# Other column groups, and aligned rows of the convolved input, in a recurrent layer's matmuls

## The diff under test

The projections of X0 and X1 are cut at 512, 1024 and 1280 columns instead of 428, 854 and 1280, the gates at 512, 1024 and 1284 instead of 428, 856 and 1284. The last group of a projection is now the context alone, so its copy out of PSUM is one instruction instead of two. x_hi and x_lo get rows of 1312 columns (5248 bytes instead of 5136) and start on a multiple of 128 bytes; only the first 1284 columns are written and read.

```diff
-GROUPS = [(0, 428), (428, 854), (854, 1280)]
+GROUPS = [(0, 512), (512, LAT), (LAT, TOK)]
...
-QGROUPS = [(0, 428), (428, 856), (856, QCOLS)]
+QGROUPS = [(0, 512), (512, LAT), (LAT, QCOLS)]
+XCOLS = 1312
...
-    xhi, xlo = m("x_hi", [P, 2, QCOLS], F32R), m("x_lo", [P, 2, QCOLS], F32R)
+    m.at = (m.at + P - 1) // P * P
+    xhi, xlo = m("x_hi", [P, 2, XCOLS], F32R), m("x_lo", [P, 2, XCOLS], F32R)
...
-                nc.scalar.activation(xhi[:, mm, :], xc[:, mm, :], ACT.Copy).then_inc(xhi_done, 1)
+                nc.scalar.activation(xhi[:, mm, 0:QCOLS], xc[:, mm, :], ACT.Copy).then_inc(xhi_done, 1)
...
-                nc.vector.tensor_tensor(xlo[:, mm, :], xc[:, mm, :], xhi[:, mm, :].bitcast(F32),
+                nc.vector.tensor_tensor(xlo[:, mm, 0:QCOLS], xc[:, mm, :], xhi[:, mm, 0:QCOLS].bitcast(F32),
                                         ALU.subtract).then_inc(xlo_done, 1)
```

## What the kernel has to compute

```python
def _rglru_coeffs(xs, w_ra, b_ra, w_ri, b_ri, lam):
    xb = xs.reshape(bsz, L, N_BLK, BLK)                     # 8 blocks of 256
    def blockdiag(w, bias):
        return jnp.einsum("blnk,dnkm->dblnm", xb, w).reshape(N_DIR, bsz, L, W_RNN) + bias[:, None, None, :]
    r = jax.nn.sigmoid(blockdiag(w_ra, b_ra))
    i = jax.nn.sigmoid(blockdiag(w_ri, b_ri))
    log_a = LRU_C * r * jax.nn.log_sigmoid(lam)[:, None, None, :]
    a = jnp.exp(log_a)
    b = jnp.sqrt(-jnp.expm1(2.0 * log_a)) * i * xs[None]
    return a, b

def _odd_mixer(...):
    z = u_lat @ w_in                                         # 1024 -> 4096: x half and gate half
    zc = u_ctx @ w_in[:, :W_RNN]
    x_l = _dwconv(z[..., :W_RNN], conv_w, left) + conv_b     # 4 taps
    x_c = _dwconv(zc, conv_w, left) + conv_b
    # coefficients and scans in both directions: context first, then latents from its last state
    y_lat = (y_l * jax.nn.silu(z[..., W_RNN:])) @ w_out
```

## Where the time went without the edit

| | |
|---|---|
| median of 3 runs | 2332.14 us (2328.21 to 2332.7) |
| profiled execution | 2330.06 us, span 2328.3 us |
| TensorE matmul (PE) busy | 2248.5 us (97%) |
| weight load (PEld) busy | 1958.6 us (84%) |
| VectorE (DVE) busy | 1511.3 us (65%) |
| ScalarE (ACT) busy | 1167.5 us (50%) |
| GpSimd (POOL) busy | 484.9 us (21%) |
| mean granted TensorE clock | 0.99 of full |

### Its profile

How to read it: one execution, slowest core, us unless ns; L and a number is a source line. 1 busy time by engine, 2 the same in 40 slices (tenths; PEclk the granted TensorE clock), 3 DMA queues, 4 the chain that set the end, 5 groups by cost and what they waited for, 6 DMA issues and landing times. The chain is left out here.

```text
span 2328.3 us, 33600 instructions
## 1 busy us (share of the span) xinstructions
PE 2248.5 (97%) x11996; PEld 1958.6 (84%) x11996; DVE 1511.3 (65%) x2407; ACT 1167.5 (50%) x1711; POOL 484.9 (21%) x287
## 2 busy tenths in 40 slices
PE   6999999999999999999997999799999999999998
PEld 4788888888888888888885888699999999998787
DVE  4576575765757657577577437648667766776755
ACT  4534544345344453444434324347876777678311
POOL 0232231322313223223230300021122112220000
PEclk9999999999999999999998999899999999999999
DMA  7111221112122112122115656201111111113521
GB/s 292 37 55 52 66 62 65 54 52 66 50 69 63 52 57 58 34 80 64 62 28 205 181 152 180 88 28 55 54 55 55 55 46 64 55 55 127 208 82 63
DMA packets 145223, 187.47 MB, mean 81 GB/s; under 512 B 50360, under 2 KB 108856, under 8 KB 142008
## 3 DMA queue, kind: packets, MB, share of 16 engines
q1 hardware_dynamic: 137592, 166.67, 22.3%
q10 hardware_dynamic: 7488, 18.88, 2.2%
HBM read 155.62 MB, written 29.88 MB: 80 GB/s over the span
## 5 line engine op out<-in xcount | busy, mean ns | idle before, releaser
L956 PE MATMUL ps<-u_hi,w_hi 128*128 128x512 f32 (+1 forms) x1464 | 533.7, 365 | 0.0
L956 PE MATMUL ps<-u_hi,w_lo 128*128 128x512 f32 (+1 forms) x1464 | 519.1, 355 | 0.0
L956 PE MATMUL ps<-u_lo,w_hi 128*128 128x512 f32 (+1 forms) x1464 | 517.8, 354 | 0.0
L956 PEld LDWEIGHTS ps<-u_hi,w_lo 128*128 128x128 f32 x1464 | 276.2, 189 | 40.1
L956 PEld LDWEIGHTS ps<-u_lo,w_hi 128*128 128x128 f32 x1464 | 277.0, 189 | 35.0
L956 PEld LDWEIGHTS ps<-u_hi,w_hi 128*128 128x128 f32 x1464 | 276.5, 189 | 35.1
L2163 PE MATMUL ps<-u_hi,o_w_hi 128*128 128x426 f32 (+2 forms) x640 | 238.2, 372 | 9.4 <-POOL o_w_lo L1738 9.4
L571 ACT ACTIVATE probs<-probs,neg_max 128x640 f32<-128x640 f32 (+1 forms) x160 | 122.8, 768 | 245.4 <-DVE neg_max L772 245.4
L2163 PE MATMUL ps<-u_hi,o_w_lo 128*128 128x426 f32 (+2 forms) x640 | 237.8, 372 | 0.0
L2163 PE MATMUL ps<-u_lo,o_w_hi 128*128 128x426 f32 (+2 forms) x640 | 237.7, 371 | 0.0
L1738 POOL TENSOR_TENSOR o_w_lo<-o_w_raw,o_w_hi 128x1024 fp32r<-128x1024 f32 x48 | 134.5, 2801 | 476.1 <-ACT o_w_hi L1757 476.1
(11 more groups left out here) (221 smaller groups left out, 4601.7 us busy)
## 6 DMA issues: line engine op xcount, KB each, us to landing
w_stage<-in_w_even SPq DMA_DIRECT2D x63, 512.0 KB, 3.5
o_w_raw<-in_w_odd SPq DMA_DIRECT2D x48, 512.0 KB, 3.5
ada_piece<-in_w_ada SPq DMA_DIRECT2D x20, 1024.0 KB, 5.4
y_tile<-y_scratch SPq DMA_DIRECT2D x40, 512.0 KB, 5.2
wout_raw<-in_w_out SPq DMA_DIRECT2D x8, 1024.0 KB, 10.1
y_scratch<-h_backward SPq DMA_DIRECT2D x16, 512.0 KB, 2.6
final_w_raw<-in_w_out SPq DMA_DIRECT2D x8, 1024.0 KB, 10.7
final_y_raw<-y_scratch SPq DMA_DIRECT2D x15, 512.0 KB, 4.3
```

The lines of the kernel that those rows point to most:

```text
L956: last = nc.tensor.matmul(ps[:, bank(j, g), 0:t - f], w[:, slot, c * P:(c + 1) * P], x[:, c, f:t], start=(c == 0 and n == 0), stop=(c == K ...
```

## Measured

The edit hardly moved the run time (+0.37%).

The changed kernel took 2339.79 us (median of 7 runs, 2336.95 to 2341.31) against 2331.58 us for the kernel before (median of 7). The ratio is 1.0037, 95% interval 1.0025 to 1.0049: slower by 8.2 us. The profiled execution has a span of 2339.5 us.

What follows compares the result with a forecast made beforehand. Two nearly equal paths, TensorE's work and one through ScalarE and VectorE, were taken to bound each recurrent block. Gains of 0.35 us a block and a little at the first, about 3 us, gave 2329.2 us, range 2324.0 to 2333.5.

Steps and rivals of the forecast that it cites:

- the path through ScalarE and VectorE: Recurrent block, up to x_lo: nearly as long as TensorE's own work; ScalarE gapless from about 1650; same 1284 columns.
- TensorE's saving: Recurrent blocks: of 5 to 8 us in all, most should not reach the end; 0.35 us a block would.
- TensorE's own saving: Recurrent block: projection about 13.83 us, 0.2 less; eight gate sets about 0.03 to 0.05 us less each.
- The prediction's sum: TensorE in the eight recurrent blocks: 0.6 to 1.0 us saved a block, 5 to 8 us in all.
- The way to the other side: GpSimd's weight splits move against VectorE's scans, binding path 0.5 us a block longer, net; 2336 us; slower 0.14.
- the 0.2 us by which it moved ScalarE: Last gate group of a block, 260 columns instead of 428: lets ScalarE finish about 0.2 us earlier.

## Looking back

### Why the prediction was wrong

The main cause: the projections' new groups start GpSimd's split of the weights for the next block's gate inputs Z0 ahead of VectorE's last product of the block (the one that ScalarE's square root waits for), where it had started behind it, and the two do not run at once. The product goes from 1.50 to 3.7 us in all seven blocks that have a next one; net of what the same meetings had cost before, VectorE's path gets 1.62 us a block longer. With GpSimd's split held behind the product, and every group of the change left as it is, the kernel took 2329.24 us beside 2329.90 for the kernel before (ratio 0.9998, 0.9988 to 1.0007), where the change alone took 2339.79 beside 2331.58.

- **That the path through ScalarE and VectorE keeps its length, since it works on the same 1284 columns,** is the step that failed. Their instructions are the same, but VectorE's durations depend on what GpSimd does meanwhile. From the product's start to the start of the convolution, VectorE went from 1690.92 to 1701.08 before and from 1693.63 to 1705.41 after: 10.16 and 11.78 us. Term by term: the product +2.19 (1.50 to 3.69), the next product -0.78 (2.28 to 1.50), the long scan -1.95 (4.30 to 2.35), the copy of 20 columns +2.16 (0.14 to 2.30), together +1.62. Before, the first split had lain mostly under the 1.34 us in which VectorE waits for ScalarE's root anyway, and cost 0.78; the second cost about the same in both kernels, 1.95 and 2.16.
- **That TensorE's saving would mostly not reach the end** held in direction. What reached VectorE's last product was 0.22 us a block, where the prediction had 0.35. With the gates' groups and the aligned rows alone, where the order held by itself, a block took 78.10 us against 78.26 before, 0.16 us less, and the ratio was 0.9992 (0.9983 to 1.0002), an interval that still holds no gain at all. The ratio of 0.9998 with the split held measures it less well, since the hold itself costs VectorE 0.32 us a block (10.48 against 10.16 us).
- **TensorE's own saving** was right for the projections and wrong for the gates. With the split held, 72 projection matmuls took 13.80 us against 14.02, close to the 13.83 worked out from the spacing at 512 and 256 columns. Thirty-six gate matmuls (two sets) took 7.00 us before and 7.00 to 7.02 in that run: at 512 columns the gates' matmuls begin 0.233 us apart in the changed kernel (1680.65 to 1683.45, twelve of them), not 0.227 as most of a projection's, so the 0.03 to 0.05 us a set that the prediction booked were not there. Aligning the rows showed no gain here; it was not run alone. The prediction's sum was also off at its upper end: twice 0.2 us and eight times 0.03 to 0.05 are 0.64 to 0.8 us a block, about 5 to 6.4 us in all, not up to 1.0 and 8.
- **The gain made the loss.** From the block's first gates, ScalarE's weight rounding, which releases the split, ended 0.36 us earlier than before (1693.50 - 1634.78 = 58.72 against 1690.93 - 1631.85 = 59.08), and VectorE's product was ready 0.22 us earlier (58.85 against 59.07). The margin had been 0.08 us. With the projections' groups alone the split won by 0.10 us and the kernel took 2338.93 us; with the gates' groups and the aligned rows alone it lost by 0.09 us and the kernel took 2328.02 us.
- **The sum.** A block is 1.62 - 0.22 = 1.40 us longer, seven times 9.8 us. The recurrent layer's part up to the first block's last product was 1.7 us shorter in the profile: its first VectorE instruction came 3.02 us later than before (1509.64 against 1506.62, a difference that arises in the first layer, which the change leaves as it was), that product only 1.33 us later. 9.8 - 1.7 = 8.1 us, and the medians differ by 8.2. The two profiled spans differ by 11.2 us, these 3.0 included.
- **TensorE's new waits for its PSUM banks,** 8.6 us, look like the cause and are an effect: the copies stand behind the square root that waits for the late product. With the split held and the same groups they are gone.
- **The way to the other side** was named as GpSimd's splits moving against VectorE's scans, at 0.5 us a block and 2336 us, with a chance of 0.14 for slower. The two engines were right, the partner was not: the long scan got 1.95 us shorter, and what got longer were a product and a copy. The size was low, at 0.5 us a block against 1.40. The chance was low too: the trace of the kernel before showed the 0.08 us between the two starts and a split of 3.68 us where others took 2.4 to 3.1, and the prediction did not read them against the 0.2 us by which it moved ScalarE.

The Trainium skill, page SBUF — State Buffer, section "SBUF: two separate sides", says that VectorE and GpSimd share one pair of ports as an exclusive lock, which whoever starts first keeps for its whole instruction, for VectorE operations in a two-port mode, or with two operands in SBUF against a GpSimd operation that reads SBUF. The traces agree: a product of 1.50 us takes 3.69 us behind a split of 2.40, a split takes 3.68 us behind a product, and a copy of 20 columns takes 2.30. Which of the two kinds the copy is, no run here shows.

### What to carry to other kernels

Before speeding up one engine, list the pairs of VectorE and GpSimd instructions on the path whose starts lie closer together than the change moves either: here 0.08 us of margin against a shift of 0.4 us on one side and 0.22 on the other. An instruction that takes 1.50 us in one place and 2.3 or 3.7 in another with the same shape is a sign of such a meeting. An order that a tie decides should be fixed by a wait or by the order of issue, and a fix has to be timed by itself: holding GpSimd's split behind the product gained 8.9 us in the changed kernel and cost 4 us in the kernel before, since there it moved the next meeting.

### What the hardware showed that was not expected

- 0.04 to 0.13 us between two starts decided whether VectorE's product took 1.50 or 3.7 us, and the same way in all seven blocks of each profiled execution: 0.05 to 0.10 us before with the product first, 0.04 to 0.08 after with the split first, 0.10 to 0.13 with the projections' groups alone.
- After TensorE had stood idle for 2.11 us, its granted clock was 0.67 in the next 1.6 us and 0.50 (1.2 GHz) in the 2 us after, and 24 matmuls took 6.3 us instead of 4.7. In the changed kernel idle times of 0.40 and 0.97 us in the same part of a block left the clock at 1.00. The slow clock makes about 1.6 of the 3.5 us a block that the kernel before lost with a 0.14 us copy moved ahead of the product (25 us in all).
- A 512-column matmul came every 0.233 us with x_hi and x_lo on aligned rows, against 0.227 in most of a projection. The first twelve projection matmuls right behind those gates came every 0.231 us as well (1687.67 to 1690.44), so the gates' operands are not the whole reason; what makes the difference stays open.
